# A two-layer hybrid trunk on one core: the stretch from mixer output to expert gather, rewritten

## The chip, the core and the metric

The kernel runs on one core of a Trainium2 chip. The metric is the device time of one execution in microseconds (us). Times at a row's start are microseconds from the start of the profiled execution. PE is TensorE, DVE is VectorE, ACT is ScalarE, POOL is GpSimd, SP is SyncE, which issues the weight transfers.

## What is computed

256 tokens of width 1024 go through two layers. Layer 0 mixes by chunkwise retention (4 heads), layer 1 by sliding-window attention (16 heads). Both layers end with a mixture of 16 experts in 4 groups, and both sub-layers with a layer norm over `ALPHA * x + f(x)`. All is float32.

```python
for i in range(DEPTH):
    mix = retention_mixer(...) if i % 2 == 0 else swa_mixer(...)
    x = layer_norm(DEEPNORM_ALPHA * x + mix, ln_gain[i, 0], ln_bias[i, 0])
    ffn = hier_moe(x, ...)
    x = layer_norm(DEEPNORM_ALPHA * x + ffn, ln_gain[i, 1], ln_bias[i, 1])

def hier_moe(x, w_group, b_group, w_router, b_router, w_in, w_out):
    group_logits = t @ w_group + b_group            # 4 groups: the best one, its softmax as gate
    exp_logits = t @ w_router + b_router            # 16 experts: the best two of that group
    top_w = softmax(top_val)                        # of the two
    # per token and chosen expert: silu(t @ w_in[:, :256]) * (t @ w_in[:, 256:]) * weight, @ w_out
```

## The kernel before

The order on each engine is written out by hand, and semaphores join the engines. Tokens lie in two tiles of 128 (`t`), the model width in eight blocks of 128 (`k`).

**Products in parts.** A product that may not be rounded is made of three float32r matmuls (`SPLIT_PRODUCTS`): ACT copies each piece of weights (128x1024) to float32r, the high part, DVE subtracts it from the original, the low part. Three pieces are in flight (`SPLIT_BUFS`). ACT may split piece p when PE has used piece p-3. Matmuls on plain float32 appear twice in the trace.

**Mixer output.** `ret_output` and the end of `attention` multiply 16 and 8 pieces by the mixer's result, piece by piece. Each piece goes to four PSUM banks (2 tiles x 2 halves of the width), 12 matmuls in all. The banks are complete, one after the other, only within the last piece (`mix_done`).

**From there to the gather.** DVE adds the residual (`mixer_residual`, `z`), then `layer_norm(0)` or `(2)` takes statistics, POOL computes `rstd` from them in two instructions (`inverse_std`: add epsilon, power), and DVE writes the normalised `x_tok` with gain and bias (`ln_rows`, kept as rows). PE transposes `x_tok`, ACT copies the transposes out, and PE computes 20 logits per token from them (`w_router`). ACT and DVE also split `x_tok` in high and low parts (`x_parts`). DVE finds the first and the second best of each group of four with `first_max` (maximum, equality, tie rule), marks the `chosen` experts, PE counts how many tokens before this one chose the same expert, and DVE turns the rank into a slot: `token_to_slot` writes `onehot` (tokens x slots, 64 slots per expert).

**Experts.** The gather multiplies `x_parts` by `onehot`, in three parts: the first four experts, the next four, then the other eight. The results pass through three PSUM banks, which ACT and DVE copy to `xsT` in turn. For pairs of experts follow `hidden` (two halves), `silu` on ACT, product with the combine weight of each slot (`cw_slots`) on DVE, `transpose_act`, `project_back`, and `scatter` back to tokens. `slot_weights` on PE computes `cw_slots` with 16 small matmuls between `hidden(0, 0)` and the second part of the gather, and `transpose_onehot` turns `onehot` for the scatter after `hidden(0, 1)`. All engines read the number of rounds (`load_rounds`; one round here) before this loop.

**POOL otherwise.** Ahead of attention POOL makes the low parts of the first two pieces (L1483), and one of each pair of rotary products (L1494). DVE's operands at L1175 and L1379 lie both in SBUF, those of the residual, of the bias add and of the scatter sum lie one in PSUM.

## Time and profile before

| | us |
|---|---|
| median of 3 runs (lowest, highest) | 648.19 (647.15, 649.61) |
| span of the profiled execution | 648.3 |
| PE busy | 564.0 (87%) |
| DVE, ACT, POOL busy | 288.4, 188.5, 37.0 |
| chain that ended last: share of PE | 81% |

The span and the median agree, so sums made in the profiled execution are sums of the time. The chain of work that ended last is followed back from the last instruction: where it lies on one engine for long, that engine is the bound there. Where it hops between engines, each hop is a wait.

### The profile page before, as it was taken

How to read it: one execution, taken by the hardware profiler on the slowest of the kernel's cores; microseconds unless marked ns; L12 is line 12 of the kernel's file. 1: busy time of each engine (PE TensorE's matmuls, PEld its weight loads, DVE VectorE, ACT ScalarE, POOL GpSimd, SP SyncE). 2: the span in 40 equal slices, each digit the busy share in tenths (PEclk: the TensorE clock that was granted, in tenths of full speed). 3: DMA queues.
4: the chain of work that ended last, by engine and by line, in shares of the span. 5: the costliest groups of instructions: out<-in, count | busy, mean ns of one | idle time of the engine just before them, and what ended most of it. 6: DMA issues, size and time to landing. Idle time of an engine off the chain costs nothing.

```text
span 648.3 us, 7090 instructions
## 1 busy us (share of the span) xinstructions
PE 564.0 (87%) x2756; PEld 385.8 (60%) x2756; DVE 288.4 (44%) x479; ACT 188.5 (29%) x309; POOL 37.0 (6%) x49
## 2 busy tenths in 40 slices
PE   3989999999999569999999579676966999999980
PEld 3979797897788557453433278563855753533430
DVE  5836566485555751122212466656366212212126
ACT  4445353444343231211001223452213121111010
POOL 0000000000000200000000411300011000000002
PEclk9999999999999758999999969856895899999996
DMA  8996455454355513998999975300321359899911
GB/s 322 417 419 222 138 188 180 144 177 148 130 195 205 244 47 130 371 424 329 424 420 420 423 307 188 104 27 1 95 101 65 119 207 421 349 401 420 424 61 65
DMA packets 22498, 153.48 MB, mean 237 GB/s; under 512 B 3008, under 2 KB 3392, under 8 KB 4416
## 3 DMA queue, kind: packets, MB, share of 16 engines
q1 hardware_dynamic: 20880, 146.14, 58.2%
q0 software_dynamic: 576, 4.19, 1.7%
q10 hardware_dynamic: 1008, 2.69, 1.1%
q8 instruction: 22, 0.36, 0.2%
q14 instruction: 12, 0.10, 0.0%
HBM read 151.97 MB, written 1.05 MB: 236 GB/s over the span
## 4 chain that ended last, share of the span: by engine, by line
PE 81%; DVE 8%; issue 4%; POOL 4%; ACT 2%; DMA 1%; DVEq 0%; POOLq 0%; SPq 0%; ACTq 0%
PE ps L585 17%; PE ps L475 14%; PE ps L607 9%; PE ps L456 8%; PE ps L527 6%; PE ps L647 6%; PE ps L619 4%; PE ps L804 4%; PE ps L557 2%; PE ps L543 1%; PE ps L763 1%; POOL swa_work L1494 1%; POOL var_eps L1455 1%; PE ps L733 1%; PE ps L663 1%
## 5 line engine op out<-in xcount | busy, mean ns | idle before, releaser
L1047 DVE TENSOR_TENSOR ret_parts<-ring_low,ret_parts 128x1024 fp32r<-128x1024 f32 x64 | 78.2, 1224 | 74.1 <-ACT ret_parts L866 73.9
L585 PE MATMUL ps<-ring_low,moe_work 128*64 128x512 f32 x400 | 100.2, 594 | 3.3 <-issue 1.7
L866 ACT ACTIVATE ret_parts<-ring_low 128x1024 fp32r<-128x1024 f32 x64 | 67.8, 1059 | 100.4 <-PE ps L475 59.4
L475 PE MATMUL ps<-ret_parts 128*128 128x512 f32 x384 | 90.1, 394 | 1.7 <-issue 1.7
L475 PEld LDWEIGHTS ps<-ret_parts 128*128 128x128 f32 x384 | 71.8, 188 | 18.1 <-issue 3.6
L585 PEld LDWEIGHTS ps<-ring_low,moe_work 128*64 128x64 f32 x400 | 32.0, 137 | 56.7 <-issue 56.4
L1300 DVE TENSOR_TENSOR moe_parts<-ps,moe_parts 128x512 fp32r<-128x512 f32 x32 | 20.6, 685 | 86.7 <-ACT moe_parts L971 86.7
L456 PE MATMUL ps<-ret_parts 128*128 128x256 f32 x384 | 49.4, 293 | 10.2 <-DVE ret_parts L1047 10.2
L971 ACT ACTIVATE moe_parts<-ps 128x512 fp32r<-128x512 f32 x32 | 17.4, 594 | 137.4 <-PE ps L607 137.4
L456 PEld LDWEIGHTS ps<-ret_parts 128*128 128x128 f32 x384 | 48.8, 201 | 10.3 <-DVE ret_parts L1047 10.2
L607 PE MATMUL ps<-ring_low,moe_work 128*64 128x512 f32 x176 | 43.8, 598 | 1.8 <-DVE moe_work L1292 1.8
L527 PE MATMUL ps<-ret_parts 128*128 128x512 f32 x192 | 44.5, 392 | 0.0
L647 PE MATMUL ps<-moe_parts 128*128 128x256 f32 (+1 forms) x192 | 39.5, 381 | 3.9 <-DVE moe_parts L1246 3.9
L527 PEld LDWEIGHTS ps<-ret_parts 128*128 128x128 f32 x192 | 35.9, 188 | 8.0 <-issue 0.5
L647 PEld LDWEIGHTS ps<-moe_parts 128*128 128x128 f32 x192 | 35.6, 253 | 8.0 <-DVE moe_parts L1246 4.0
L619 PE MATMUL ps<-moe_parts 128*128 128x512 f32 x128 | 33.5, 404 | 3.0 <-DVE moe_parts L1300 3.0
L585 PE MATMUL ps<-ring_high,moe_work 128*64 128x512 f32 x112 | 35.7, 593 | 0.0
L1455 POOL TENSOR_SCALAR var_eps<-mean_var 128x1 f32<-128x1 f32 x16 | 12.3, 766 | 406.3 <-DVE mean_var L1169 259.4
L733 PE MATMUL ps<-swa_parts 128*128 128x512 f32 (+1 forms) x144 | 29.6, 372 | 0.0
L619 PEld LDWEIGHTS ps<-moe_parts 128*128 128x128 f32 x128 | 22.9, 189 | 10.5 <-DVE moe_parts L1300 4.7
L543 PE MATMUL ps<-cst,x_tok 128*128 128x128 f32 x48 | 11.7, 425 | 19.6 <-DVE x_tok L1180 19.6
L733 PEld LDWEIGHTS ps<-swa_parts 128*128 128x128 f32 x144 | 25.5, 207 | 4.0 <-issue 0.4
(168 smaller groups left out, 594.0 us busy)
## 6 DMA issues: line engine op xcount, KB each, us to landing
ring_low<-in_w_moe_in SPq DMA_DIRECT2D x50, 1024.0 KB, 8.4
ring_low<-in_w_ret_in SPq DMA_DIRECT2D x23, 1024.0 KB, 9.7
ring_low<-in_w_moe_out SPq DMA_DIRECT2D x22, 1024.0 KB, 10.4
ring_high<-in_w_moe_in SPq DMA_DIRECT2D x14, 1024.0 KB, 9.1
ring_high<-in_w_moe_out SPq DMA_DIRECT2D x10, 1024.0 KB, 8.0
ring_low<-in_w_ret_out SPq DMA_DIRECT2D x8, 1024.0 KB, 4.8
ln_rows<-in_ln_rows POOLq DMA_DIRECT2D x4, 1024.0 KB, 6.0
ring_low<-in_w_swa_in SPq DMA_DIRECT2D x3, 1024.0 KB, 15.9
```

The source lines that it names most:

```text
L456: last = mm(ps[:, j, half * S:(half + 1) * S], w[:, b, k, :], xT_parts[:, a, k, :], start=(k == 0 and n == 0), stop=(k == KT - 1 and n == 2))
L475: last = mm(ps[:, (2 * j + t) % 3, :], xT_parts[:, a, 2 * i + k, t * P:(t + 1) * P], w[:, b, k, :], start=(i == 0 and k == 0 and n == 0), ...
L527: last = mm(ps[:, 2 * t + n, :], yT_parts[:, a, h * 4 + k, t * P:(t + 1) * P], w[:, b, 0, n * BANK:(n + 1) * BANK], start=(h == 0 and k == ...
L585: last = mm(ps[e * SLOTS:(e + 1) * SLOTS, 4 + i % 2, :], xsT[:, half * KT // 2 + k, (2 * i + e) * SLOTS:(2 * i + e + 1) * SLOTS], w[e][:, ...
L607: last = mm(ps[e * SLOTS:(e + 1) * SLOTS, 6 + n, :], actT[:, f, e * SLOTS:(e + 1) * SLOTS], w[e][:, f, n * BANK:(n + 1) * BANK], start=(f ...
L619: last = mm(ps[:, 2 * t + n, :], onehotT[:, i, t * P:(t + 1) * P], y_parts[:, part, n * BANK:(n + 1) * BANK], start=(i == 0 and part == 0) ...
L647: last = mm(ps[:, 5 + q % 3, 0:slots.stop - slots.start], x_parts[:, a, t, q % KT * P:(q % KT + 1) * P], onehot[:, t, slots], start=(a == ...
L733: last = mm(ps[:, (4, 0, 2)[part] + t, 0:n], swa_xT_parts[:, a, first + k, t * P:(t + 1) * P], w[:, b, k, :], start=(first + k == 0 and i ...
L804: last = mm(ps[:, 2 * t + n, :], oT_parts[:, a, k, t * P:(t + 1) * P], w[:, b, 0, n * BANK:(n + 1) * BANK], start=(k == 0 and i == 0), sto ...
L866: af(w_parts[:, p % SPLIT_BUFS, 0, :], ring_low[:, u % RET_RING, p % 2 * PIECE:(p % 2 + 1) * PIECE], ACT.Copy).then_inc(w_high, 1)
L1047: tt(w_parts[:, b, 1, :], ring_low[:, u % RET_RING, p % 2 * PIECE:(p % 2 + 1) * PIECE], w_parts[:, b, 0, :].bitcast(F32), ALU.subtract).th ...
L1300: tt(y_parts[:, 1, cols], ps[:, 6 + b, :], y_parts[:, 0, cols].bitcast(F32), ALU.subtract)\
```

## The change

- The last three pieces of the mixer output are multiplied bank by bank instead of piece by piece (`output_tail`), with the transposes of tile 0 ahead of the last bank.
- The router works on transposes of the residual sum `z`, not of the normalised `x_tok`. Gain, mean and bias are folded into `w_router` and `b_router` at the start of the kernel (`norm_columns`, `fold_norm`, `fold_router`, `fold_sums_in`: 1 transpose and 2 matmuls of 128x320 on PE, some ten instructions on DVE and one more transfer on ACT's queue). `rstd` is applied to the 20 logits.
- `x_tok` is normalised without gain and bias, in one instruction per tile. They are applied as scale and bias of the instructions that copy the gather's results out.
- The experts are ranked by comparing all pairs in each group of four (`rank_rows`). What only the weights need moves behind `onehot`.
- Low part of tile 0 on POOL, that of tile 1 on DVE behind `onehot`. The first three blocks of the gather start with the high parts.
- `slot_weights` on PE is gone: `transpose_onehot` is now a float32r matmul with 160 columns, 128 of the identity and 32 of combine weights. Its second half stands after `hidden(1, 0)`. DVE picks the slot's weight out of 32 columns with a mask.
- The residual for the second norm, `ALPHA * (x_tok * gain + bias)`, is made by four POOL instructions on 128x1024. It was one ACT copy.
- Adding epsilon moves from POOL to DVE. On POOL the statistics of `layer_norm(1)` now come ahead of the two low parts for attention (L1483 before, L1668 now).
- DVE builds masks and two copies of the identity ahead of its third piece of weights.

The core of the diff:

```diff
-                    if not (h == HR - 1 and k == DV // P - 1):
-                        last.then_inc(w_used, 1)
-            def transpose_x(n, t):
+                                          start=(k == 0 and i == 0), stop=False)
+                    last.then_inc(w_used, 1)
+            def output_tail(L, parts, pieces):
+                end = (HR * DV // P, HPG)[L]
+                for t in range(TT):
+                    for n in range(2):
+                        if (t, n) == (1, 1):
+                            transpose_z(L, 0)
+                        for k in range(end - SPLIT_BUFS, end):
+                            w = pieces(k)
+                            for i, (a, b) in enumerate(SPLIT_PRODUCTS):
+                                last = mm(ps[:, 2 * t + n, :], parts[:, a, k, t * P:(t + 1) * P],
+                                          w[:, b, 0, n * BANK:(n + 1) * BANK],
+                                          start=False, stop=(k == end - 1 and i == 2))
+                        last.then_inc(mix_done, 1)
+            def transpose_z(L, t):
...
-                    pe.wait_ge(xT_ready, 4 * L + 2 * t + 2)
-                    if t == 0:
-                        pe.wait_ge(params_in, 64)
-                        pe.wait_ge(z_ready, 8 * L + 4)
+                    if t == 1:
+                        transpose_z(L, 1)
                     for k in range(KT):
-                        last = mm(ps[:, 0, t * 32:t * 32 + NR], xT[:, k, t * P:(t + 1) * P],
+                        if k % 4 == 0:
+                            pe.wait_ge(zT_ready, 4 * L + 2 * t + k // 4 + 1)
+                        last = mm(ps[:, t, 0:NR], zT[:, k, t * P:(t + 1) * P],
                                   w_router[:, L, k, :], start=(k == 0), stop=(k == KT - 1))
                     last.then_inc(m["logits_ps"], 1)
...
-                def slot_weights():
-                    pe.wait_ge(m["combine_ready"], 1)
-                    for i in range(PAIRS):
-                        for t in range(TT):
-                            last = mm(ps[:, 0, 2 * i:2 * i + 2],
-                                      onehot[:, t, i * P:(i + 1) * P].bitcast(F32),
-                                      combine[:, t, 2 * i:2 * i + 2], start=(t == 0), stop=(t == TT - 1))
-                    last.then_inc(m["cw_ps"], 1)
...
+                def transpose_onehot(r, half):
+                    if half == 0:
+                        pe.wait_ge(ident_ready, 2)
+                        pe.wait_ge(m["combine_ready"], 1)
+                    for j in range(PAIRS // 2):
+                        i = half * PAIRS // 2 + j
+                        if half:
+                            pe.wait_ge(m["ohT_ready"], 8 * r + j + 1)
+                            pe.wait_ge(m["cw_ready"], 2 * r + 1)
                         for t in range(TT):
-                            c = (i * TT + t) * P
-                            last = nc.tensor.transpose(ps[:, c // BANK, c % BANK:c % BANK + P],
-                                                       onehot[:, t, i * P:(i + 1) * P].bitcast(F32), ident)
-                        if i % 2:
-                            last.then_inc(m["ohT_ps"], 1)
+                            n = P + 2 * NE
+                            last = mm(ps[:, j, t * P:t * P + n], onehot[:, t, i * P:(i + 1) * P],
+                                      spread[:, t * n:(t + 1) * n], start=(t == 0), stop=(t == TT - 1),
+                                      skip_group_check=True)
+                        last.then_inc(m["ohT_ps"], 1)
...
+                        for q in range(3):
+                            product(q, 0, 0)
+                            product(q, 0, 1)
+                        pe.wait_ge(m["x_low_pool"], 1)
+                        for q in range(3):
+                            product(q, 1, 0)
+                        pe.wait_ge(m["x_low"], 1)
+                        for q in range(3):
+                            product(q, 1, 1).then_inc(m["gather_ps"], 1)
...
+            def scale_rows(L):
+                act.wait_ge(ln_in, 16 * (2 * L + 1))
+                af(ln_rows[:, :, :], ln_rows[:, :, :], ACT.Copy, scale=ALPHA).then_inc(rows_scaled, 1)
...
+            def mixer_norm(L):
+                def residual(t, half):
+                    i = 2 * t + half
                     dve.wait_ge(mix_done, 4 * L + i + 1)
                     if L == 0 and i == 0:
                         dve.wait_ge(x_in, 16)
-                    cols = slice((i % 2) * BANK, (i % 2 + 1) * BANK)
-                    stt(z[:, i // 2, cols], x_tok[:, i // 2, cols], ALPHA, ps[:, i, :],
-                        ALU.mult, ALU.add).then_inc(z_ready, 1)
+                    cols = slice(half * BANK, (half + 1) * BANK)
+                    stt(z[:, t, cols], x_tok[:, t, cols], ALPHA, ps[:, i, :], ALU.mult, ALU.add)\
+                        .then_inc(z_ready, 1)
+                def normalise(t):
+                    dve.wait_ge(ln_rstd, 4 * L + t + 1)
+                    ts(x_tok[:, t, :], z[:, t, :], mean_var[:, t, 0:1], rstd[:, t:t + 1],
+                       ALU.subtract, ALU.mult).then_inc(M[L]["xn_ready"], 1)
+                residual(0, 0)
+                half_stats(2 * L, 0, 0)
+                residual(0, 1)
+                then(half_stats(2 * L, 0, 1))
+                whole_stats(0)
+                residual(1, 0)
+                half_stats(2 * L, 1, 0)
+                normalise(0)
+                residual(1, 1)
+                then(half_stats(2 * L, 1, 1))
+                whole_stats(1)
+                normalise(1)
...
+            def rank_rows():
+                shape = [P, TT * (1 + G), G, G]
+                one = by_row(logits).unsqueeze(3).to_broadcast(shape)
+                other = by_row(logits).unsqueeze(2).to_broadcast(shape)
+                tt(r_gt[:, :, :, :], other, one, ALU.is_gt)
+                then(tt(r_same[:, :, :, :], other, one, ALU.is_equal))
+                then(tt(r_same[:, :, :, :], r_same[:, :, :, :], comes_first[:, :, :].unsqueeze(1).to_broadcast(shape),
+                        ALU.mult))
+                then(tt(r_gt[:, :, :, :], r_gt[:, :, :, :], r_same[:, :, :, :], ALU.add))
+                then(nc.vector.tensor_reduce(by_row(r_rank), r_gt[:, :, :, :], AX.X, ALU.add))
...
-                   picked[:, :, :].rearrange("p t (g e) -> p t g e", g=G), ALU.mult)\
+                    dve.wait_ge(m["logits_ps"], t + 1)
+                    last = stt(logits[:, t, :], ps[:, t, 0:NR], rstd[:, t:t + 1], b_router[:, L, :],
+                               ALU.mult, ALU.add)
+                then(last)
+                rank_rows()
+                then(ts(of_group[:, :, :], r_rank[:, :, 0:G], 0.0, None, ALU.is_equal))
+                group = of_group[:, :, :].unsqueeze(3).to_broadcast([P, TT, G, E])
+                stt(chosen[:, :, :].rearrange("p t (g e) -> p t g e", g=G),
+                    r_rank[:, :, G:NR].rearrange("p t (g e) -> p t g e", g=G), 1.5, group, ALU.is_lt, ALU.mult)\
                     .then_inc(m["chosen_ready"], 1)
-                tt(r_dt[:, :, :], r_second[:, :, :], r_first[:, :, :], ALU.subtract)\
-                    .then_inc(m["exp_arg"], 1)
                 dve.wait_ge(m["rank_ps"], 1)
                 dve.wait_ge(m["chosen_ready"], 1)
...
+            def mixture(L):
+                m = M[L]
+                add, mult = ALU.add, ALU.mult
+                pool.wait_ge(m["x_high"], 1)
+                nc.gpsimd.tensor_tensor(x_parts[:, 1, 0, :], x_tok[:, 0, :], x_parts[:, 0, 0, :].bitcast(F32),
+                                        ALU.subtract).then_inc(m["x_low_pool"], 1)
+                pool.wait_ge(rows_scaled, L + 1)
+                pool.wait_ge(xT_ps, 8 * L + 4)
+                pool.wait_ge(m["xn_ready"], TT)
+                for t in range(TT):
+                    nc.gpsimd.tensor_tensor(z[:, t, :], x_tok[:, t, :], ln_rows[:, 0, :], mult)\
+                        .then_inc(pool_const, 1)
+                for t in range(TT):
+                    pool.wait_ge(pool_const, 1 + 2 * L + t + 1)
+                    nc.gpsimd.tensor_tensor(z[:, t, :], z[:, t, :], ln_rows[:, 1, :], add)\
+                        .then_inc(m["z_scaled"], 1)
+                pool.wait_ge(m["z_scaled"], TT)
+                load_rows(2 * L + 1)
...
             layer_norm(0)
+            mixture(0)
+            layer_norm(1)
             for p in range(FIRST_BY_POOL):
                 pool.wait_ge(swa_w_high, p + 1)
                 nc.gpsimd.tensor_tensor(swa_w_parts[:, p, 1, :], swa_piece(p),
                                         swa_w_parts[:, p, 0, :].bitcast(F32), ALU.subtract)\
                     .then_inc(swa_w_low_pool, 1)
-            layer_norm(1)
+            pool.wait_ge(x_ready, 4)
+            load_rows(2)
```

What stands on DVE between the mixer's output and the first one-hots. Before, behind the residual sum and statistics of tile 1 (the second norm writes `x_tok` with gain and bias):

```order
L1207 TENSOR_TENSOR moe_parts<-x_tok,moe_parts 128x1024 x2
L1211 TENSOR_TENSOR logits<-ps,b_router 128x40
L1193 TENSOR_REDUCE r_first<-logits 128x10
L1195 TENSOR_TENSOR r_eq<-logits,r_first 128x40
L1196 TENSOR_TENSOR r_eq<-r_eq,cst 128x40
L1198 TENSOR_REDUCE r_tie<-r_eq 128x10
L1200 TENSOR_TENSOR oh_first<-r_eq,r_tie 128x40
...
L1220 TENSOR_TENSOR picked<-oh_first,oh_second 128x32
L1221 TENSOR_TENSOR chosen<-oh_first,picked 128x32
```

Now, from the normalisation of tile 1 on:

```order
L1308 TENSOR_SCALAR x_tok<-z,mean_var,rstd 128x1024
L1364 SCALAR_TENSOR_TENSOR logits<-ps,rstd,b_router 128x20 x2
L1352 TENSOR_TENSOR r_gt<-logits 128x160
L1353 TENSOR_TENSOR r_same<-logits 128x160
L1354 TENSOR_TENSOR r_same<-r_same,comes_first 128x160
L1356 TENSOR_TENSOR r_gt<-r_gt,r_same 128x160
L1357 TENSOR_REDUCE r_rank<-r_gt 128x40
L1368 TENSOR_SCALAR of_group<-r_rank 128x8
L1370 SCALAR_TENSOR_TENSOR chosen<-r_rank,of_group 128x32
```

Fourteen steps became nine of up to 160 elements, and the low parts left their place ahead of the logits.

On POOL at the same place, from the powers of the first norm to the statistics of the second. Before:

```order
L1459 TENSOR_TENSOR rstd<-var_eps,minus_half 128x1
L1477 DMA ln_rows<-in_ln_rows 128x2048
L1483 TENSOR_TENSOR swa_parts<-ring_low,swa_parts 128x1024 x2
L1455 TENSOR_SCALAR var_eps<-mean_var 128x1
L1459 TENSOR_TENSOR rstd<-var_eps,minus_half 128x1
```

Now:

```order
L1623 TENSOR_TENSOR rstd<-var_eps,minus_half 128x1 x10
L1648 TENSOR_TENSOR moe_parts<-x_tok,moe_parts 128x1024
L1654 TENSOR_TENSOR z<-x_tok,ln_rows 128x1024 x2
L1658 TENSOR_TENSOR z<-z,ln_rows 128x1024 x2
L1640 DMA ln_rows<-in_ln_rows 128x2048
L1623 TENSOR_TENSOR rstd<-var_eps,minus_half 128x1 x2
L1668 TENSOR_TENSOR swa_parts<-ring_low,swa_parts 128x1024 x2
```

Five large instructions came between the first norm and the second, and the two low parts for attention moved behind the second norm's powers.

On DVE behind the first one-hots, up to the gather's first copy out. Before, the combine weights (L1255 to L1266, ten instructions) follow at once. Now these stand ahead of them and two behind them:

```order
L1401 TENSOR_TENSOR moe_parts<-x_tok,moe_parts 128x1024
L1404 TENSOR_SCALAR oh_first<-r_rank 128x40
L1405 TENSOR_SCALAR oh_second<-r_rank 128x40
L1406 TENSOR_REDUCE r_first<-logits 128x10
L1408 TENSOR_TENSOR r_diff<-logits,r_first 128x8
L1410 TENSOR_TENSOR r_rest<-oh_second,logits 128x40
L1411 TENSOR_REDUCE r_second<-r_rest 128x10
L1413 TENSOR_TENSOR r_dt<-r_second,r_first 128x10
...
L1428 TENSOR_TENSOR combine<-of_group,weight 128x32
L1430 CAST spread<-combine 128x2x16
L1431 TENSOR_TENSOR spread<-combine,spread 128x2x16
```

DVE's first copy out of the gather comes behind all of these.

## Rows read from the trace of the kernel before

**Rows 1.** The chain that ended last, layer 0: start us, us, what

```profile
209.98 2.73 DVE z L1159 x4
...
219.72 3.60 PE ps L557 x16
...
229.43 0.21 DVE logits L1211
...
232.51 0.20 DVE chosen L1221
...
235.17 6.68 PE ps L647 x32
```

**Rows 2.** The same chain, gather of layer 1, and one float32 matmul in retention

```profile
71.99 0.86 PE ps L500 x2
...
501.46 6.66 PE ps L647 x32
```

**Rows 3.** Timeline of the start: start us, us, engine, line, operation; then idle before

```profile
17.01 2.35 DVE L1047 TENSOR_TENSOR ret_parts<-ring_low,ret_parts 128x1024 fp32r<-128x1024 f32 x2
```

**Rows 4.** Windows of L456: us, PE busy (count), weight loads, PEclk, DMA

```profile
18.40:21.30 2.90, 2.90 (x27) 2.90 (x26) 1.00 1.02 427
```

**Rows 5.** Timeline of the last pieces in retention

```profile
203.66 8.32 PE L527 MATMUL ps<-ret_parts 128*128 128x512 f32 x36
...
203.92 1.06 ACT L866 ACTIVATE ret_parts<-ring_low 128x1024 fp32r<-128x1024 f32 x1 [1.66 <-PE ps L527]
205.01 1.22 DVE L1047 TENSOR_TENSOR ret_parts<-ring_low,ret_parts 128x1024 fp32r<-128x1024 f32 x1 [1.50 <-ACT ret_parts L866]
```

**Rows 6.** POOL's line L1455, all 16: ns min/median/max

```profile
L1455 POOL TENSOR_SCALAR var_eps<-mean_var x16: 212/764/1314, 75.4 to 641.8; 128x1 f32<-128x1 f32 x16
```

**Rows 7.** Timeline of the first norm, DVE and POOL

```profile
214.18 1.28 DVE L1175 SCALAR_TENSOR_TENSOR z<-z,mean_var,ln_rows 128x1024 f32<-128x1024 f32 x1
214.23 1.31 POOL L1455 TENSOR_SCALAR var_eps<-mean_var 128x1 f32<-128x1 f32 x1 [34.88 <-DVE mean_var L1169]
```

**Rows 8.** Timeline of the rotary products in attention

```profile
391.30 0.29 DVE L1379 TENSOR_TENSOR swa_work<-swa_work,cos 128x128 f32<-128x128 f32 x1
...
393.73 0.46 POOL L1494 TENSOR_TENSOR swa_work<-swa_work,sin 128x128 f32<-128x128 f32 x1 [2.40 <-DVE swa_work L1370]
...
393.96 0.37 DVE L1379 TENSOR_TENSOR swa_work<-swa_work,cos 128x128 f32<-128x128 f32 x1
```

**Rows 9.** POOL's line L1483: ns min/median/max

```profile
L1483 POOL TENSOR_TENSOR swa_parts<-ring_low,swa_parts x2: 2373/2390/2407, 365.8 to 368.2; 128x1024 fp32r<-128x1024 f32 x2
```

**Rows 10.** Timeline of the gather's start, ACT and DVE

```profile
234.90 1.28 ACT L959 ACT_TABLE_LOAD   x1 [1.88 <-DVE more_rounds L1238]
...
236.40 0.38 ACT L959 ACTIVATE moe_work<-ps 128x256 f32<-128x256 f32 x1 [0.21 <-PE ps L647]
...
237.50 0.42 DVE L1275 COPY moe_work<-ps 128x256 f32<-128x256 f32 x1 [0.93 <-PE ps L647]
```

**Rows 11.** Timeline behind hidden(0, 0), layer 0

```profile
246.25 3.73 PE L663 MATMUL ps<-combine,moe_parts 128*128 128x2 f32 x32
...
249.84 5.56 PE L647 MATMUL ps<-moe_parts 128*128 128x256 f32 x32
```

**Rows 12.** Windows: us, busy of PE, PEld, DVE, ACT, POOL (count), PEclk, DMA

```profile
203.80:212.00 8.20, 8.18 (x37) 6.43 (x35) 3.25 (x4) 1.06 (x1) 0.00 (x0) 1.00 0.72 275
...
217.00:235.00 18.00, 11.19 (x53) 10.21 (x53) 11.75 (x36) 7.87 (x11) 2.50 (x3) 0.51 0.29 112
...
...
251.50:254.50 3.00, 3.00 (x16) 3.00 (x15) 0.76 (x2) 0.77 (x2) 0.00 (x0) 0.50 0.49 205
```

**Rows 13.** The chain that ended last: transposed one-hots, layer 0

```profile
258.99 1.90 PE ps L633 x16
```

**Rows 14.** Timeline ahead of attention

```profile
377.64 1.41 DVE L1180 SCALAR_TENSOR_TENSOR x_tok<-z,rstd,ln_rows 128x512 f32<-128x512 f32 x2 [0.84 <-POOL rstd L1459]
...
380.39 15.96 PE L733 MATMUL ps<-swa_parts 128*128 128x256 f32 x84
```

More of the change, by code:

```diff
@@ L642, in gather @@
+                    for q in range(first, (part + 1) * KT):
                         if q >= 3:
@@ L646, in gather @@
                             for t in range(TT):
[L647 to L650 removed]
+                                last = product(q, a, t)
                         last.then_inc(m["gather_ps"], 1)
```

340 lines of the change are left out of this document (208 added, 132 removed).

## The prediction, made before the changed kernel was run

> **What bounds the kernel now.** I read the chain of waits first. For most of the span it lies on PE, so work on other engines counts only where PE waits for it. Between the mixer's output and the gather it hops from engine to engine: the first residual sum starts at 209.98, the router of tile 0 at 219.72, DVE has the logits at 229.43 and marks the chosen experts at 232.51, and the gather starts at 235.17 [rows 1]. PE's output ends at 203.66 + 8.32 = 211.98 [rows 5]. So 23.2 us per layer pass between two busy stretches of PE. Layer 1 has the same order, with its gather at 501.46 [rows 2]. The windows say the second thing: PE runs at full clock (2.4 GHz) up to 212, at half (0.51) from 217 to 235 and again at 0.50 from 251.5 to 254.5, behind the 32 records of two columns at 246.25 [rows 11, 12].
>
> The change shortens this hop, takes a piece of PE's work away behind it, and puts new work at the start and on POOL. I sum in the profiled execution (span 648.3, median 648.2).
>
> **The start: +2.2.** DVE gets masks and two identity copies ahead of its third piece. The nearest prices are small steps of DVE at some 0.2 us (fourteen from 229.43 to 232.71 make 0.23 each [rows 1]) and one 128x256 of about 0.35: 1.2 us for the six. The cover is thin: DVE's third low part runs from 17.01, two take 2.35 [rows 3], so it is ready at 18.25, and PE wants the third piece at 18.40 [rows 4]. PE then waits 1.0 (bounds 0.5 and 1.3). The fold adds two float32 matmuls of 320 columns on PE; one of 512 takes 0.86 [rows 2], so 0.54 each, with a small transpose 1.2. Nothing covers it, as PE is full there. The other DVE work of the fold and the extra transfer lie beside PE.
>
> **The output's last pieces: PE 2.0 later, and worth it.** Bank by bank, PE needs the last piece after six matmuls of 0.227 us (36 records in 8.3 [rows 5]), at 203.8 + 1.4 = 205.2. Its low part ends at 205.01 + 1.22 = 206.2 [rows 5]. So PE waits 1.1, eight transposes add 0.9, and the output ends at 214.0. In return tile 0 is summed and its statistics taken before.
>
> **From there to the gather: -2.3 per layer.** Last sum to 214.7 (2.73 for four [rows 1]), half the statistics and epsilon to 215.7, power to 216.3. In the rows before, the power and the way back to DVE take 0.76 of DVE's 0.84 of idle time [rows 14]. On PE the router of tile 0 starts at 214.0 at full clock, so 1.8 instead of 3.60 [rows 1], then come transposes, ACT's copies and tile 1: logits at 218.8. If nothing else stood in the way, DVE's shorter ranking (nine steps, five of them of 160 elements, 2.3 in sum against 3.3) would mark the experts at 221.1. From 232.71 to 235.17 there are 2.5 to the gather [rows 1], so it would start at 223.6, 11.6 earlier.
>
> POOL stands in the way. DVE and POOL hold each other up in this trace. POOL's addition of epsilon to one column takes 0.21 at the least and 1.31 at the most [rows 6], and the long ones run beside DVE's L1175, which ends at 214.18 + 1.28 = 215.46, the addition at 215.54 [rows 7]. The other way round there is one case: DVE's 128x128 product at L1379 takes 0.29 alone, and 0.37 when it starts at 393.96 beside a POOL product that ends at 394.19; it ends 0.14 behind that, which is its 128 elements [rows 8]. So an instruction of either that starts second waits for the whole of the first, if DVE reads two operands from SBUF as in these rows. The Trainium skill, "SBUF — State Buffer", section "Who interferes with whom", says so too: an exclusive lock, and the second to issue "fully blocks". By this rule the change should gain little here.
>
> In the changed kernel POOL goes from the power at 216.3 straight to its low part of tile 0, 2.39 us [rows 9], to 218.7. DVE hears of the power some 0.1 later and normalises tile 1 behind it, to 219.3. That starts POOL's four residual instructions, 4 x 2.39 = 9.6. Beside them stand DVE's four pairwise steps, which read SBUF twice. Each gets its turn behind one of POOL's, so the fourth ends at about 229.6. Three steps more give the experts at 230.4, and the gather starts at 232.9, 2.3 earlier than 235.17. If DVE gets two steps into each turn it is 232.3; if POOL goes first four times, 233.6.
>
> **The gather's first part: +2.7 per layer.** Now the copies out start 1.23 (ACT) and 2.33 (DVE) behind the gather [rows 10] and PE is not held. In the change ACT reaches its exponentials behind DVE's low part (1.2) and six small steps, that is 2.5 behind the one-hots, then reads the rounds in 0.9 (of the 1.88 idle in [rows 10], DVE's flag takes the rest) and loads its table in 1.28: first copy 4.4 behind the gather's start. DVE has nine instructions more, 2.7, so 5.0. PE does three blocks, 2.6 at half clock, waits to 4.8, and does five of 0.86 (6.68 for eight [rows 1]): 9.1 instead of 6.7, +2.4 (from +1.0, if the clock rises under way). I add 0.3 for a piece of `hidden` at half clock.
>
> **Behind hidden(0, 0): -5.3 per layer.** `slot_weights` goes, 249.84 - 246.25 = 3.6 [rows 11]. The second part of the gather took 5.56 with PE at half clock for 3 us [rows 11, 12]. At full clock a matmul of 256 columns takes 0.12 (24 in 2.9 [rows 4]), so 32 take 3.9: 1.7 less. Bounds 0 and 1.8. The one-hots: 16 transposes take 1.90 [rows 13], 16 float32r matmuls of 160 columns are not in the trace. By the float32r row of 256 columns [rows 4] they take 1.9, by the float32 row of 512 columns [rows 2] 0.27 each, 4.3. I take the first, since both operands are float32r as at L456: 0, up to +2.4. DVE's mask and sum and ACT's four copies stand ahead of `act` of pairs 0 and 1; `hidden(1, 0)` and `hidden(2, 0)`, 3.6 each, hide them with 0.2 to spare.
>
> **The second norms: +2.8 and -0.3.** With epsilon on DVE the power alone is POOL's, but L1175 is issued ahead of it and holds it: 0.2 per tile gained. Ahead of attention the two low parts on POOL now follow the power of tile 1 at once, 2.39 each, and DVE's two halves of `x_tok`, which read `z` and a gain row from SBUF, find POOL busy. The first waits 1.9 more than at 377.64, the second up to 2 more, and PE needs both for attention, which starts at 380.39 [rows 14]: +3 (bounds -0.4 and +3.9). At the end of the kernel POOL has nothing else: -0.3. Weights are no new bound: all loads of a layer shift with the pieces that free their slots.
>
> **Sum.** +2.2 + 2 x (-2.3 + 2.7 - 5.3) + 2.8 - 0.3 = -5.1, so 643.1. With the bounds of the small terms this case holds 638 to 648.
>
> **Rivals.**
> *POOL runs beside DVE unhindered.* For: [rows 8] is one short case, and POOL has hardly worked beside DVE before. Against: [rows 6, 7], eight cases the other way. Then -11.6 in place of -2.3 twice, and -0.8 and -1.2 at the second norms: 2.2 - 28.4 - 2.0 = -28.2, so 620.
> *POOL costs only its first instruction.* DVE waits for the low part and the first product, then stays ahead in every gap. For: DVE's next step is 0.03 behind the last. Against: POOL would be waiting already. The experts are marked at 223.8, the gather starts at 226.3, 8.9 earlier; with half the loss ahead of attention: 2.2 - 23.0 + 1.4 = -19.4, so 629.
> *The one-hots run in four passes*, +2.4 per layer on the forecast: 643.1 + 4.8 = 648, no change. For: 160 columns are fewer than any float32r row has.
> *The clock stays low, and the kernel gets slower.* PE stops and goes in the gather's first part. If the clock does not rise before `hidden(0, 0)` and the second part of the gather are through, they cost 3.6 more and 6.9 instead of 3.9, 6.6 per layer: 643.1 + 13.2 = 656. It decides whether PE is at half clock when `hidden(0, 0)` starts. Against: the five blocks from 4.8 to 9.1 are dense, as the whole part was before.
>
> **How the numbers follow.** Forecast 0.53, unhindered 0.17, first instruction only 0.13, four passes 0.10, low clock 0.07. The likeliest gives 643. The range must reach to both fast cases and to no change: 619 to 649 leaves out the low clock and the tails. A measurement can tell about 0.5%, 3.2 us. Faster than 645 are both fast rivals (0.30) and seven tenths of the forecast (0.37), so 0.67; within 0.5% the rest of it but a little and the four passes, 0.24; slower 0.09.
>
> **What would show it.** In the new profile: DVE's steps of 128x160 with 2 us between them beside POOL's four 128x1024, or 0.3 apart (the unhindered case). DVE's first copy out of the gather some 5 us behind the gather's start. The second part of the gather at PEclk 1.00 and about 4 us. The 128x160 matmuls at 0.12 or 0.27. PE's third piece 1 us later than 18.40. Attention's first matmul behind two low parts on POOL. The forecast is wrong if POOL and DVE overlap freely, or if the hand-over to ACT and DVE in the gather is earlier than counted.

## The result, and the profile after

| | before | after |
|---|---|---|
| median us (lowest, highest) | 648.83 (647.15, 649.98) | 653.45 (650.27, 656.67) |
| ratio, 95% interval | | 1.0075 (1.0059 to 1.0092) |
| span of the profiled execution | 648.3 | 649.7 |
| DVE, POOL busy | 288.4, 37.0 | 315.4, 52.3 |

The change makes the kernel slower by 0.75%, where 643.1 was forecast. The two profiled spans differ by 1.4 only: other executions of the kernel before had spans of 643.0 to 648.5, of the changed one 648.0 to 654.4, with the mean granted clock at 0.914 in the shortest and 0.904 in the longest, so the pair at hand understates the loss by some 3 us.

That the span before (648.3) and the median (648.19) agree is chance. The time of an execution is 1.8 us above its span in the kernel before and 2.2 to 2.3 above it in the changed one, and 648.3 is among the longest spans of the kernel before (median 646.6 in 29 executions). The forecast is a difference, -5.1, and doesn't depend on it; but some 0.4 us of the loss lie outside the spans, where no row shows them.

The chain of waits of the changed kernel, over its first 75 us (start us, us, what):

```profile
19.34 23.25 DMA r_gt<-in_ln_rows
...
42.73 0.34 PE ps L530
43.06 12.69 PE ps L497 x48
55.75 1.08 PE ps L536 x4
56.83 11.51 PE ps L478 x96
```

The same stretch of the kernel before:

```profile
37.09 11.16 PE ps L475 x48
48.25 11.51 PE ps L456 x96
```

Three losses stand here. The second block of head 0's projections (L475, now L497) starts at 43.06 instead of 37.09, 5.97 later: PE waits for the new transfer of gains and biases, which `norm_columns` (L530) transposes. Then the block takes 12.69 instead of 11.16. Then come the fold's matmuls, 1.08. Together 8.58 us by 57 us. The DMA issues of this kernel (the last number is us from issue to landing) show 32 KB that take nearly as long as the 1 MB next to it.

```profile
x_tok<-in_x_rows ACTq DMA_DIRECT2D x1, 1024.0 KB, 27.6
...
r_gt<-in_ln_rows ACTq DMA_DIRECT2D x1, 32.0 KB, 23.3
```

Why the block is longer shows in the windows of the changed kernel (us, busy of PE, PEld, DVE, ACT, POOL with counts, PEclk, DMA share, GB/s), and in the line's durations (ns min/median/max):

```profile
36.00:43.00 7.00, 0.66 (x4) 0.19 (x2) 1.31 (x2) 2.03 (x3) 0.00 (x0) 0.75 1.02 409
43.00:49.50 6.50, 6.50 (x23) 5.24 (x23) 2.01 (x6) 1.06 (x1) 0.00 (x0) 0.74 0.74 310
```

```profile
L497 PE MATMUL ps<-ret_parts x50: 387/390/794, 35.8 to 55.4; 128*128 128x512 f32 x50
```

PE idled for 6.3 us, and its granted clock, 1.00 up to 36 us, fell to half (1.2 GHz) and stayed there for the first matmuls behind the wait, up to 0.79 us each instead of 0.39. Some four of these are the 1.5 us.

Between the mixer and the gather (timeline of DVE and of POOL):

```profile
225.84 2.83 DVE L1308 TENSOR_SCALAR x_tok<-z,mean_var,rstd 128x1024 f32<-128x1024 f32 x1 [0.66 <-POOL rstd L1623]
...
229.09 2.27 DVE L1352 TENSOR_TENSOR r_gt<-logits 128x160 f32<-128x160 f32 x1
...
236.15 2.35 DVE L1356 TENSOR_TENSOR r_gt<-r_gt,r_same 128x160 f32<-128x160 f32 x1
238.53 0.32 DVE L1357 TENSOR_REDUCE r_rank<-r_gt 128x40 f32<-128x160 f32 x1
```

```profile
225.77 2.35 POOL L1648 TENSOR_TENSOR moe_parts<-x_tok,moe_parts 128x1024 fp32r<-128x1024 f32 x1
228.83 4.73 POOL L1654 TENSOR_TENSOR z<-x_tok,ln_rows 128x1024 f32<-128x1024 f32 x2 [0.72 <-DVE x_tok L1308]
233.52 4.79 POOL L1658 TENSOR_TENSOR z<-z,ln_rows 128x1024 f32<-128x1024 f32 x2
```

Each of DVE's four pairwise steps (L1352 to L1356, 2.27 to 2.46 each) ends behind one of POOL's four instructions; the reduction behind them, beside none, takes 0.32. This is the lock of [rows 7, 8], step by step as forecast. The last pieces, which answer to [rows 5], and the gather with its copies, [rows 10] (timelines of PE and ACT):

```profile
212.65 1.52 PE L578 MATMUL ps<-ret_parts,ret_y 128*128 128x512 f32 x6
215.28 5.06 PE L578 MATMUL ps<-ret_parts,ret_y 128*128 128x512 f32 x21 [1.11 <-DVE ret_parts L1139]
...
241.92 2.90 PE L705 MATMUL ps<-moe_parts 128*128 128x256 f32 x12 [2.04 <-DVE moe_parts L1393]
246.41 4.87 PE L705 MATMUL ps<-moe_parts 128*128 128x256 f32 x20 [1.59 <-ACT moe_work L1047]
```

```profile
244.49 1.28 ACT L1047 ACT_TABLE_LOAD   x1 [0.70 <-issue]
245.79 1.02 ACT L1047 ACTIVATE moe_work<-ps,ln_cols 128x256 f32<-128x256 f32 x2
```

The chain behind the gather, which answers to [rows 11, 13], with the one-hot matmuls (L696) at 0.13 each:

```profile
252.22 3.65 PE ps L641 x16
255.88 4.03 PE ps L705 x32
...
263.49 1.05 PE ps L696 x8
...
268.13 1.05 PE ps L696 x8
```

And ahead of attention, [rows 14] (timeline of POOL, then of DVE):

```profile
381.70 5.09 POOL L1668 TENSOR_TENSOR swa_parts<-ring_low,swa_parts 128x1024 fp32r<-128x1024 f32 x2
```

```profile
377.08 1.41 DVE L1336 SCALAR_TENSOR_TENSOR x_tok<-z,rstd,ln_rows 128x512 f32<-128x512 f32 x2 [0.53 <-POOL rstd L1623]
...
381.82 5.51 DVE L1336 SCALAR_TENSOR_TENSOR x_tok<-z,rstd,ln_rows 128x512 f32<-128x512 f32 x2 [0.51 <-POOL rstd L1623]
```

With the starts of PE's stages in both traces, each forecast step can be set beside what it cost. "Later by" is the start after less the start before; "step" is its change over the stage.

| start of | before | after | later by | step | forecast |
|---|---|---|---|---|---|
| head 1's projections | 48.25 | 56.83 | 8.6 | +8.6 | +2.2 |
| last three pieces, layer 0 | 203.80 | 212.65 | 8.9 | +0.3 | 0 |
| gather, layer 0 | 235.17 | 241.92 | 6.8 | -2.1 | -2.3 |
| hidden(0, 0) | 242.66 | 252.22 | 9.6 | +2.8 | +2.7 |
| project_back(0) | 265.44 | 270.02 | 4.6 | -5.0 | -5.3 |
| project_back(7) | 359.93 | 364.62 | 4.7 | +0.1 | 0 |
| attention | 380.39 | 388.68 | 8.3 | +3.6 | +2.8 |
| output of layer 1 | 453.58 | 460.20 | 6.6 | -1.7 | 0 |
| gather, layer 1 | 501.46 | 505.77 | 4.3 | -2.3 | -2.3 |
| hidden(0, 0) | 508.93 | 515.58 | 6.7 | +2.3 | +2.7 |
| project_back(0) | 531.72 | 533.37 | 1.7 | -5.0 | -5.3 |
| end of the span | 648.3 | 649.7 | 1.4 | -0.3 | -0.3 |

### The profile page after: what moved, and what is told of

Its sections match the earlier page's. It is cut to its first block, busy times and chain, and to the rows that moved or that the text cites. A ratio compares the mean times of both kernels' runs of the same rounds, so it can differ in the third digit from the quotient of the medians.

```text
span 649.7 us, 7007 instructions
## 1 busy us (share of the span) xinstructions
PE 547.6 (84%) x2697; PEld 368.5 (57%) x2697; DVE 315.4 (49%) x509; ACT 193.2 (30%) x317; POOL 52.3 (8%) x43
## 4 chain that ended last, share of the span: by engine, by line
PE 71%; DVE 13%; issue 5%; DMA 4%; ACT 3%; POOL 2%; ACTq 0%; POOLq 0%; DVEq 0%; SPq 0%
PE ps L641 17%; PE ps L497 12%; PE ps L663 9%; PE ps L478 6%; PE ps L705 5%; PE ps L675 4%; PE ps L563 4%; DMA r_gt<-in_ln_rows 4%; PE ps L874 3%; PE ps L578 2%; PE ps L833 1%; POOL swa_work L1680 1%; DVE x_tok L1336 1%; PE ps L803 1%; POOL rstd L1623 1%
## 5 line engine op out<-in xcount | busy, mean ns | idle before, releaser
L497 PE MATMUL ps<-ret_parts 128*128 128x512 f32 x384 | 91.7, 399 | 0.0
L497 PEld LDWEIGHTS ps<-ret_parts 128*128 128x128 f32 x384 | 72.9, 191 | 16.5 <-issue 1.4
L1469 DVE TENSOR_TENSOR moe_parts<-ps,moe_parts 128x512 fp32r<-128x512 f32 x32 | 20.6, 686 | 86.8 <-ACT moe_parts L1060 86.8
L478 PE MATMUL ps<-ret_parts 128*128 128x256 f32 x384 | 49.8, 293 | 11.1 <-DVE ret_parts L1139 11.1
L1623 POOL TENSOR_TENSOR rstd<-var_eps,minus_half 128x1 f32<-128x1 f32 x16 | 12.7, 794 | 538.1 <-DVE var_eps L1292 381.1
L478 PEld LDWEIGHTS ps<-ret_parts 128*128 128x128 f32 x384 | 48.8, 201 | 11.5 <-DVE ret_parts L1139 11.3
L705 PEld LDWEIGHTS ps<-moe_parts 128*128 128x128 f32 x192 | 33.4, 233 | 13.7 <-DVE moe_parts L1393 4.0
L563 PE MATMUL ps<-ret_parts,ret_y 128*128 128x512 f32 x156 | 36.6, 394 | 0.2 <-DVE ret_parts L1139 0.2
L563 PEld LDWEIGHTS ps<-ret_parts,ret_y 128*128 128x128 f32 x156 | 29.2, 188 | 7.0 <-DVE ret_parts L1139 0.6
L1440 DVE TENSOR_SCALAR moe_work<-ps,ln_cols 128x256 f32<-128x256 f32 (+1 forms) x24 | 15.2, 632 | 29.2 <-PE ps L705 27.6
L675 PEld LDWEIGHTS ps<-moe_parts 128*128 128x128 f32 x128 | 22.8, 188 | 10.5 <-DVE moe_parts L1469 4.7
```

The source lines that it names most:

```text
L478: last = mm(ps[:, j, half * S:(half + 1) * S], w[:, b, k, :], xT_parts[:, a, k, :], start=(k == 0 and n == 0), stop=(k == KT - 1 and n == 2))
L497: last = mm(ps[:, (2 * j + t) % 3, :], xT_parts[:, a, 2 * i + k, t * P:(t + 1) * P], w[:, b, k, :], start=(i == 0 and k == 0 and n == 0), ...
L563: last = mm(ps[:, 2 * t + n, :], yT_parts[:, a, k, t * P:(t + 1) * P], w[:, b, 0, n * BANK:(n + 1) * BANK], start=(k == 0 and i == 0), sto ...
L675: last = mm(ps[:, 2 * t + n, :], onehotT[:, i, t * P:(t + 1) * P], y_parts[:, part, n * BANK:(n + 1) * BANK], start=(i == 0 and part == 0) ...
L705: return mm(ps[:, 5 + q % 3, 0:slots.stop - slots.start], x_parts[:, a, t, q % KT * P:(q % KT + 1) * P], onehot[:, t, slots], start=(a == ...
L1469: tt(y_parts[:, 1, cols], ps[:, 6 + b, :], y_parts[:, 0, cols].bitcast(F32), ALU.subtract)\
```

## The experiments

Unless said otherwise the base is the changed kernel, and times are medians. The kernel before ran beside each of them, at 648.4 to 649.4.

**late_columns** moves PE's transpose and the fold behind later blocks, and DVE's part of the fold with them.

```diff
-                if h == 0:
-                    norm_columns()
+                if h == 1:
+                    fold_router()
...
-                if h == 0:
-                    fold_router()
+                if h == 0:
+                    norm_columns()
```

> Against the changed kernel: PE's transpose of the gain and bias columns stands behind head 0's last projection (PE would reach it at about 48 us, the transfer landed at 42.6), the fold's two matmuls behind the value projection of head 1; DVE's parts move with them. Theory A (the wait for the transfer is the loss at the start, with the half-clock matmuls that follow it): project_qk(1) starts at about 49.3 instead of 56.8, PE shows no wait for a transfer, and the time falls from 653.5 to about 645 to 646; the runs lie within some 3 us of each other again. Rival B (PE's wait only uncovers that the weights of head 1 are late, since the DMA engines are full from 25 to 43 us): the gap moves to the first pieces of head 1 and the time stays at 651 to 653.

647.85 (ratio to before 0.9985, 0.9968 to 1.0001), 5.6 under the changed kernel. The second block of L497 stands at 39.22 and takes 11.16 again, head 1 starts at 50.59, and PE waits for no transfer. The gap did not move to the weights. Theory A holds and rival B falls, though the time is 2 us over the number named. Part of that is clock: this execution's second 48 matmuls of L478 took 7.50, in the next experiment 6.01, and `hidden(0, 0)` of layer 1 took 5.57 instead of 3.65.

**columns_first** leaves PE's order alone and issues the transfer first in its queue. It also gives the transfer a semaphore of its own: PE waits for this one alone, where it waited for it together with four others.

```diff
-                pe.wait_ge(params_in, 80)
+                pe.wait_ge(cols_in, 16)
...
+                act.dma_start(ln_stage, ...).then_inc(cols_in, 16)
                 act.dma_start(decay, d["decay"]).then_inc(decay_in, 16)
...
-                act.dma_start(ln_stage, ...).then_inc(params_in, 16)
```

> Against the changed kernel: the 64x128 transfer of gains and biases is issued on ACT's queue ahead of the decay table instead of behind six other transfers, PE's order is unchanged. Theory A1 (its place in the queue makes it late): it lands by about 22 to 28 us, in place of 42.6, PE does not wait, project_qk(1) starts at about 49.5, time 645 to 647; the six others land some 2.5 us later each, of which none is waited for. Rival A2 (it is late for its shape, 64 rows of 512 bytes beside the full weight queue, wherever it stands): it still takes 20 us, lands at about 40, and the time is 650 to 652.

646.28 (0.9978, 0.9961 to 0.9995). DMA issues of its page, with the median us to landing:

```profile
r_gt<-in_ln_rows ACTq DMA_DIRECT2D x1, 32.0 KB, 6.8
```

The chain of this kernel has no transfer in it:

```profile
25.22 10.91 PE ps L498 x48
...
37.86 11.17 PE ps L498 x48
49.03 1.08 PE ps L537 x4
50.11 11.51 PE ps L479 x96
```

Issued first, it lands after 6.8 us instead of 23.3, in the same full stretch. Place is what made it late, not its shape of 64 rows. Head 1 starts at 50.11, 1.86 later than before the change: the forecast's +2.2, once the wait is gone. The semaphore is needed for that too. `sinks`, one of the four others, now lands 23.0 behind its issue at 19.37, at 42.4. An estimate from that landing: had PE still waited for all five, the early place alone would have won it 0.2 us; no run shows this. `hidden(0, 0)` of layer 1 took 5.56 here. The Trainium skill ("DMA: Bandwidth & Descriptors", section "Queues, rings and completion order") says that on each DMA engine descriptors are consumed in ring order, and that the engine takes turns between its queues; the landings agree: in the changed kernel `b_router`, `sinks` and the new one land at 38.1, 39.9 and 42.6, one behind the other, beside SP's 1 MB transfers.

**columns_last** is the opposite dose: the transfer goes behind the 1 MB of `x_tok`.

```diff
                 act.dma_start(x_tok[:, :, :], d["x_rows"]).then_inc(x_in, 16)
+                act.dma_start(ln_stage, ...).then_inc(params_in, 16)
```

> Against the changed kernel: the transfer of gains and biases is issued behind the 1 MB of x_tok on ACT's queue and not ahead of it, PE's order is unchanged. Theory (it lands in its queue's turn and PE stands until then): it lands at about 47.5 instead of 42.6, PE's wait grows from 6.3 to about 11, project_qk(1) starts at 61.3 to 61.8 instead of 56.8, and the time is 5 us more, 658. The matmuls behind the wait cost the same 1.5 us at half clock, not more. Rival (the queues deliver by size, and small transfers pass): it lands at 42 to 43 as before and nothing changes.

659.64 (1.0147, 1.0115 to 1.0178), 6.2 slower than the changed kernel, 4.7 by the two ratios. Its chain:

```profile
19.63 26.99 DMA r_gt<-in_ln_rows
...
47.09 13.31 PE ps L497 x48
```

It lands at 46.62, and head 1 starts 4.7 later. The block behind the longer wait takes 13.31, 0.6 more than forecast, at a granted clock of 0.69 from 48 to 54 us. Three places, three starts: the wait is the transfer's. Behind the start, `hidden(0, 0)` took 5.55 and 5.58 in the two layers of this profile, which may be the rest of the 6.2, if there is one.

**pool_late** hangs each of POOL's four residual instructions on an `act` of pairs 2 to 5.

```diff
                 for t in range(TT):
+                    pool.wait_ge(m["act_done"], 3 + t)
                     nc.gpsimd.tensor_tensor(z[:, t, :], x_tok[:, t, :], ln_rows[:, 0, :], mult)
...
+                    pool.wait_ge(m["act_done"], 5 + t)
                     pool.wait_ge(pool_const, 1 + 2 * L + t + 1)
```

> Against the changed kernel: POOL's four residual instructions wait, one each, until the act of pairs 2 to 5, so none stands beside DVE's ranking; POOL's low part of tile 0 stays where it is. Theory (lock between POOL and DVE): the five ranking steps take 0.3 us or less each instead of 2.4, the gather starts 8 to 9.5 us earlier behind the tail (20 to 21 us behind the first matmul of the tail instead of 29.3), in both layers, and the time falls by 16 to 19 to about 635 to 637. If the steps stay at 2.4 us, the length is their own (four-dimensional operands on DVE) and the time stays near 653. DVE's steps beside the four instructions in the experts are held by up to 2.4 each, which PE's 12.7 us per pair should hide: 0 to 2 us lost.

636.55 (0.9814, 0.9796 to 0.9833), 16.9 less. Timeline of DVE in this kernel:

```profile
228.24 0.33 DVE L1352 TENSOR_TENSOR r_gt<-logits 128x160 f32<-128x160 f32 x1
...
228.84 0.32 DVE L1354 TENSOR_TENSOR r_same<-r_same,comes_first 128x160 f32<-128x160 f32 x1
```

The steps take 0.33 instead of 2.4. The gather stands 21.0 us behind the last pieces' first matmul (211.73 to 232.77) in place of 29.3. Beside the experts the same four instructions cost PE nothing: project_back(0) to (7) takes 94.6, as before. `hidden(0, 0)` of layer 0 took 5.46 instead of 3.65, at a granted clock of 0.66.

**pool_half** keeps the two products beside the ranking and delays the two additions.

> Against the changed kernel: of POOL's four residual instructions only the two products stay where they are, beside DVE's ranking; the two additions wait for pairs 4 and 5. Theory (an exclusive turn: each of POOL's instructions holds one of DVE's two-operand steps): two of the five ranking steps still take 2.3 to 2.4 us, the other three 0.3, the gather starts about 25.2 us behind the tail's first matmul (29.3 with four, 21.0 with none), and the time is 645. Rival (only POOL's first instruction costs, DVE then stays ahead): one long step at most, the gather at 23 or less, 641.

644.35 (0.992, 0.9895 to 0.9945). Timeline of DVE:

```profile
228.00 2.13 DVE L1352 TENSOR_TENSOR r_gt<-logits 128x160 f32<-128x160 f32 x1
230.05 2.46 DVE L1353 TENSOR_TENSOR r_same<-logits 128x160 f32<-128x160 f32 x1
232.54 0.32 DVE L1354 TENSOR_TENSOR r_same<-r_same,comes_first 128x160 f32<-128x160 f32 x1
```

Two instructions, two long steps, and the gather 25.1 behind the last pieces' start (211.40 to 236.48). With none, two and four of them it is 21.0, 25.1 and 29.3: 2.1 us per instruction. "Only the first instruction costs" is refuted. `hidden(0, 0)` took 5.45 and 5.61 in this profile, the longest of the five executions.

**splits_ahead** puts POOL's two low parts for attention ahead of the power again.

```diff
-            layer_norm(1)
             for p in range(FIRST_BY_POOL):
                 ...
+            layer_norm(1)
```

> Against the changed kernel: POOL's two low parts of attention's first pieces stand ahead of the power of the second norm again, as before the change. Theory: DVE's x_tok of tile 1 takes 1.4 us instead of 5.5, attention starts 3.7 to 4.1 us earlier behind the experts, time falls by about that, to 649.5. Rival: POOL's low parts now hold DVE's last sums of z or its statistics instead, and less than 1.5 us is won.

648.68 (1.0005, 0.9985 to 1.0025), 4.8 less. Timelines of POOL and DVE in this kernel:

```profile
370.00 4.70 POOL L1667 TENSOR_TENSOR swa_parts<-ring_low,swa_parts 128x1024 fp32r<-128x1024 f32 x2 [131.25 <-ACT swa_parts L1022]
```

```profile
370.03 2.48 DVE L1495 TENSOR_TENSOR z<-z,ps 128x512 f32<-128x512 f32 x4 [0.23 <-PE ps L675]
373.12 1.29 DVE L1287 BATCH_NORM_STATS2 stats<-z 128x6 f32<-128x512 f32 x2 [0.61 <-DVEq L1500]
...
381.31 1.41 DVE L1336 SCALAR_TENSOR_TENSOR x_tok<-z,rstd,ln_rows 128x512 f32<-128x512 f32 x2 [0.52 <-POOL rstd L1623]
```

`x_tok` of tile 1 takes 1.41 instead of 5.51, and from project_back(7) to attention it is 20.0 instead of 24.1. What stands beside POOL now is not held: sums that read one side from PSUM (0.62 each) and statistics of one operand (0.64 each) take what they take in the changed kernel, where POOL is idle there.

**start_clear** is columns_first with DVE's masks and identity copies moved from ahead of the third piece to the tenth.

> Against columns_first (early place of the transfer on ACT's queue): DVE's masks and identity copies, which stood ahead of its third piece, follow at the tenth piece. Theory: PE's first block of L497 starts 0.8 to 1.0 us earlier and the time is 645.3 (columns_first 646.3), that is, of the start only the fold's 1.1 us on PE and the small transpose are left over the kernel before. Rival: PE is held at the third piece by something else (ACT's high part), and nothing changes.

644.97 (0.9969, 0.9944 to 0.9994). Head 1 starts 0.8 earlier than in columns_first, so DVE's masks cost that. The medians differ by 1.3, less than either kernel's scatter of 5 us. Head 1 starts at 49.33, 1.08 us later than before the change, and that is what the fold's matmuls on PE take.

**all_four** joins early transfer, late masks, `pool_late` and `splits_ahead`, and lets POOL's low part of tile 0 wait for DVE's normalised tile 1.

> Against the changed kernel: early transfer, masks late, POOL's residual at pairs 2 to 5, the two low parts for attention ahead of the norm, and POOL's low part of tile 0 behind DVE's normalised tile 1. If the four savings add (-7.2, -1, -16.9, -4.8, with nothing for the last, since tile 1's logits wait for PE and not for DVE): 623.5. If PE's clock is at half when hidden(0, 0) starts, as in pool_late (5.5 instead of 3.7 us in layer 0), up to 4 more; if the weights become the bound behind the faster hop, PE shows waits for ring transfers in the experts and it is 627 or more.

624.95 (0.9648, 0.9611 to 0.9686). The first four savings add to within 1.5 us. The last edit gives nothing: the gather comes 21.0 behind the last pieces' start, as in pool_late, though DVE's L1308 had been held from 0.80 to 2.83 there. POOL's low part now stands beside the first ranking step instead, which takes 0.84 and not 0.33. `hidden(0, 0)` of layer 1 took 5.5 this time:

```profile
486.30 5.52 PE ps L642 x16
491.82 4.02 PE ps L706 x32
```

**gather_first** is all_four with the combine weights computed behind the copies of the gather's first part.

```diff
                     gathered(0)
+                    weights_first()
                     token_to_slot(r, 1)
                     gathered(1)
+                    weights_second()
```

`weights_first` goes up to the arguments of ACT's exponentials, which moved into the loop too; `weights_second` makes gates, weights and `spread`.

> Against all_four: the combine weights (DVE's 20 small steps, ACT's two exponentials) are computed behind the copies of the gather's first part and not ahead of them, inside the loop. Theory (these steps and the table load ahead of the first copy are the +2.7): first copies 1.3 (ACT) and 2.4 us (DVE) behind the gather's start instead of 3.9 and 5.0, hidden(0, 0) 7.5 behind it instead of 10.3, time 5 to 5.6 us under all_four, 618. Rival: the exponentials and their table load now hold the copies of the second part, or the weights are late for the one-hot matmuls; then PE waits there and 2 us or less per layer are won. A second rival: ACT loads its table at the head of the loop in any case, then the first copy is at 2.5.

618.78 (0.955, 0.9516 to 0.9583), 6.2 under all_four, with the same work. Its chain in layer 1:

```profile
474.88 2.48 PE ps L704 x10
...
477.39 0.57 ACT moe_work L1042
...
478.00 3.72 PE ps L704 x20
...
481.75 0.55 DVE moe_work L1414
...
482.66 3.65 PE ps L640 x16
```

From the gather to `hidden(0, 0)` it is 7.8 in both layers (9.8 and 9.5 in all_four), `hidden(0, 0)` takes 3.65 in both, and nothing waits for the later weights (17.8 from there to project_back(0)). ACT's first copy comes at 2.5 behind the gather's start, the second rival's number, but not for its reason. ACT in layer 0:

```profile
228.14 1.02 ACT L1042 ACTIVATE moe_work<-ps,ln_cols 128x256 f32<-128x256 f32 x2 [8.24 <-PE ps L704]
```

ACT waits for PE and not for its table: with the high parts of three blocks first, PE's first block is complete only with its tenth matmul, 2.48 behind the gather's start. The theory's 618 came out all the same. The steps to `hidden(0, 0)` gave 1.95 and 1.7 where 2.8 was expected, and PE's clock gave 1.9 in layer 1.

**piece_by_piece** is all_four with the last three pieces multiplied piece by piece over the four banks, and tile 0 transposed behind them.

> Against all_four: the last three pieces of each mixer's output are multiplied piece by piece over all four banks, as in the kernel before, and tile 0 is transposed behind them. Theory (the output ends 2.5 us later tile by tile, but tile 0's sums and statistics lie under it): the output ends 8.2 us behind its first matmul instead of 10.6, yet DVE's chain of sums, statistics and normalising starts only then, and the gather comes 1.5 to 2 us later per layer: time 3 to 4 us over all_four. Rival: the stretch is as long either way (the wait for the last piece and the order cancel): within 1 us.

626.4 (0.9663, 0.9625 to 0.9701), 1.45 over all_four. The gather comes 21.6 and 21.4 behind the last pieces' start instead of 21.0 and 20.6. So tile by tile is worth 0.5 to 0.8 us per layer, less than half of what I expected.

## Why the prediction was wrong, point by point

In the kernel before, these two transfers stand in ACT's queue one behind the other, and the change puts the new one between them (the transfer of `sinks`, with its start and its us to landing; then a line of the DMA issues):

```profile
L854 ACTq DMA_DIRECT2D sinks<-in_sinks x1: 453/453/453, 18.8 to 18.8; - x1
...
DMA to landing us min/median/max: 21.0/21.0/21.0
```

```profile
x_tok<-in_x_rows ACTq DMA_DIRECT2D x1, 1024.0 KB, 25.5
```

- **The start: the step that failed.** The forecast said that "the other DVE work of the fold and the extra transfer lie beside PE". The transfer does not. PE's `norm_columns` waits for it, at 36.4 us, and it lands at 42.59. Forecast +2.2, measured +8.6: 6.0 of later start, 1.5 of half clock behind it, 1.08 for the fold's matmuls as forecast. DVE's masks delay PE's third piece by 0.84 (forecast 1.0, though the forecast's own prices for the six make 1.35 and not 1.2); in this kernel the wait covers that, as PE stands until 42.59 either way. columns_first gives 1.9 for the whole once the transfer is early, and columns_last 4.7 more when it is late. The answer stood in the trace of the kernel before, in the two transfers above: `sinks`, 4 KB, landed at 39.8, behind the 36.4 at which PE would ask, and `x_tok`, issued at 19.3, at 44.8. I read the durations of what the change computes and did not read the landing time of what it loads.
- **The last pieces** held: a wait of 1.11 (forecast 1.1), transposes of 0.87 (0.9), the output complete 10.6 behind its last pieces' start (10.2). That they are "worth it" is right but small, 0.5 to 0.8.
- **To the gather** held in mechanism and size, -2.1 and -2.3 against -2.3. A part of the match is luck: the forecast's own terms put the end of the fourth step at 219.3 + 9.6 + 0.3 = 229.2 and not at 229.6, and DVE's second normalised tile came 0.5 later than forecast (16.0 behind the last pieces' start, not 15.5). POOL unhindered falls with the steps of 2.3 to 2.5, which pool_late brings to 0.33; "only its first instruction" falls with pool_half.
- **The gather's first part** held, +2.8 and +2.3 against +2.7: DVE's first copy 5.0 behind the gather's start, ACT's 3.9 (forecast 4.4). What the forecast left out is that PE's new order holds the first copy to 2.5 in any case (gather_first).
- **Behind hidden(0, 0)** held, -5.0 in both layers against -5.3. The second part of the gather takes 4.03 (3.9), the one-hot matmuls 2.1 (1.9), so the rival of four passes is refuted.
- **The second norms**: +3.6 ahead of attention, inside the bounds given; the 2.8 of the sum was short, since POOL and DVE took turns on both halves. The end held.
- **Attention** was forecast unchanged and is 1.7 shorter in this pair. Its first 48 matmuls took 7.06 instead of 7.77, at a higher granted clock; in columns_first they took 8.24. From attention's start to its last product with `v` the kernels of this study, alike there, take 69.0 to 71.5, so the difference is the execution's and not the change's.
- **The low clock** as a rival had the right mechanism at the wrong place. In the profiled execution of this kernel it did not fall on `hidden(0, 0)`; it fell on the block behind the unforeseen wait. On `hidden(0, 0)` it fell in eight of the ten variants' profiles: in both layers in columns_last and pool_half, in one in late_columns, columns_first, pool_late, start_clear, all_four and piece_by_piece, and in none in splits_ahead and gather_first. Each time it cost 1.8 to 2.0 us and not the 3.6 I had set.

The start isn't the whole of the miss. With it mended the change is a gain, but less than half of the one forecast: columns_first, the changed kernel with its transfer issued first and waited for alone, runs at 646.28, 2.1 under the kernel before beside it, where the sum said 5.1. In the profiled pair the steps other than the start and attention add to -5.6, where the sum had -7.3: 0.8 of the difference is the norm ahead of attention, 0.6 what stands behind `hidden(0, 0)`, 0.3 the stretch up to the last pieces. That the pair would come to -5.1 with a start of +2.2 rests on attention's 1.7, which is luck. What remains of the 3 us lies in the 0.4 outside the spans and, not shown but likely, in the clock: `hidden(0, 0)` of layer 1 in columns_first lost 1.9. What stays open is which executions lose the clock at which stretch: each kernel here has one profile, its `hidden(0, 0)` shows the half clock in no layer, in one or in both, and no run tells what decides. By an estimate from these rows, twice 1.9, times of these kernels can differ by up to 4 us for this alone, so the readings of the small effects rest on the starts of stages.

## What to carry to other kernels

A small transfer costs what stands ahead of it in its queue: before putting a wait on a new transfer into a full stretch, read when its neighbours in that queue land, issue first what PE needs first, and let PE wait for that transfer alone. Keep POOL's wide instructions away from DVE's short two-operand steps on the critical path: here each cost 2.1 us, four of them 8.3 per layer, and beside the experts they cost nothing. When PE stops for some microseconds, add the half-clock matmuls behind the wait to the wait.

## What the runs showed that I had not expected

- Which DVE instructions POOL holds. Those with two operands in SBUF were held wherever they came second in these rows. L1308, a TENSOR_SCALAR with one such operand that does 1024 columns in 0.80 (L1331, with two, takes 1.28), was held too: 2.83. Sums with one operand in PSUM (0.62) and statistics (0.64) beside POOL's 4.70 were not. The Trainium skill ("SBUF — State Buffer", section "Who interferes with whom") has these classes: two SBUF inputs, or a two-port fast mode, as tensor_scalar can enter; the rows agree.
- POOL is held as well. Its two low parts took 5.09 beside DVE's `x_tok` and 4.70 beside the sums.
- Half-clock matmuls cost 1.5 us behind a wait of 6.3, and 2.1 behind one of 10.5.
- A transfer of 32 KB took 23.3, 6.8 or 27.0 us by its place in the queue.
- The best version, gather_first, is 4.5% faster than the kernel before and does the same work as the changed kernel: only the order of one transfer, of POOL's instructions, of DVE's small steps and of ACT's exponentials differs, with the semaphores that go with it.
